# Scan stage: sigmoid gates as a tanh and an affine pass, hand-placed table loads, and a wait of VectorE for GpSimd

## The edit

A gate tile's sigmoid becomes tanh(x/2) into an fp32 buffer and then 0.5 t + 0.5 into the bfloat16 tile, one tile later in ScalarE's list. TensorE takes the bank back when the tanh is done. All of ScalarE's table loads are placed by hand: in the scan stage one set holds tanh and sine, and only a GELU changes it. VectorE's frac(g + 3) waits until both demodulations of group g are done. ScalarE waits for the tables' last products before the stage, as its new buffer lies over the attention masks.

```diff
+        thb = [view(6720 + 512, [512], F32), sgf1]
...
             elif q >= 6:
-                PE.wait_ge(sg_done, q - 5 if q < 10 or q >= 122 else q - 1)
+                PE.wait_ge(th_done, q - 5 if q < 10 or q >= 122 else q - 1)
...
-            PE.wait_ge(sg_done, 128)
+            PE.wait_ge(th_done, 128)
             pe_glu(0)
...
             def pre_dt():
                 A.wait_ge(c2_in, 16)
+                A.preload_act_table_set("exp_and_others")
                 A.activation(out=dtv, in_=C("ldt"), func=AF.Exp).then_inc(tab_act, 1)
+                A.preload_act_table_set("sqrt_and_others")
...
+            def finish(q):
+                n2, mo = q // 8, q % 8
+                A.wait_ge(th_done, q + 1)
+                if n2 >= 2 and mo == 0:
+                    A.wait_ge(sg_out[n2 % 2], 16 * (n2 // 2))
+                A.activation(out=sgo[n2 % 2][:, mo, :], in_=thb[q % 2], func=AF.Identity, scale=0.5, bias=0.5).then_inc(sg_done, 1)
+
             def sig(q):
                 n2, mo = q // 8, q % 8
                 A.wait_ge(gate_done, q + 1)
+                if q >= 2:
+                    A.wait_ge(sg_done, q - 1)
+                A.activation(out=thb[q % 2], in_=gate_bank(q), func=AF.Tanh, scale=0.5).then_inc(th_done, 1)
+                if q >= 1:
+                    finish(q - 1)
                 if mo == 0 and n2 >= 1:
                     store_sg(n2 - 1)
                     if n2 % 2 == 0 and n2 // 2 + 1 < 8:
                         load_h(n2 // 2 + 1)
-                if n2 >= 2 and mo == 0:
-                    A.wait_ge(sg_out[n2 % 2], 16 * (n2 // 2))
-                A.activation(out=sgo[n2 % 2][:, mo, :], in_=gate_bank(q), func=AF.Sigmoid).then_inc(sg_done, 1)
...
             def gelu(q4):
                 A.wait_ge(ycm_done, 8 * q4 + 8)
+                A.preload_act_table_set("gelu_apprx_tanh_and_others")
                 for cb in range(2):
                     A.activation(out=Y[:, cb], in_=Y[:, cb], func=AF.Gelu_apprx_tanh).then_inc(gelu_done, 1)
 
             A.wait_ge(pv_done, 64)
+            A.wait_ge(tab_done, 64)
+            A.preload_act_table_set("silu_and_others")
...
                 if g >= 8 and g % 8 == 0:
                     gelu(g // 8 - 1)
+                    A.preload_act_table_set("silu_and_others")
...
             for q in range(116, 128):
                 sig(q)
+            finish(127)
             store_sg(15)
...
             A.wait_ge(gs_done, 64)
+            A.preload_act_table_set("sigmoid_and_others")
             for q in range(32):
...
         def act_ffn():
+            A.preload_act_table_set("silu_and_others")
...
                 if g + 3 < 32:
+                    DV.wait_ge(gs_done, 2 * g + 2)
                     frac(g + 3)
```

More of the change, by code:

```diff
@@ L281, in build @@
         O_done, ycm_done = sem("O_done"), sem("ycm_done")
-        gate_done, sg_done = sem("gate_done"), sem("sg_done")
+        gate_done, th_done, sg_done = sem("gate_done"), sem("th_done"), sem("sg_done")
         sg_out = [sem("sg_out%d" % k) for k in range(2)]
@@ L600, in S @@
                 if g == 1:
-                    PE.wait_ge(sg_done, 8)
+                    PE.wait_ge(th_done, 8)
                 if g >= 2:
@@ L616, in O @@
                 if g == 0:
-                    PE.wait_ge(sg_done, 10)
+                    PE.wait_ge(th_done, 10)
                 if g >= 2:
```

## The program it belongs to

```python
h = rmsnorm(x, norm1_g)
q, k, v, u, g_attn, g_ssm = split(h @ w_in)          # gates: 2 x 1024 columns
# S5 per direction: h_t = lam_bar * h_{t-1} + b_bar u_t (complex), y = Re(C h) + D u
y = gelu(y); ssm = y * sigmoid(y @ w_glu)
merged = sigmoid(g_attn) * (attn @ w_attn_branch) + sigmoid(g_ssm) * (ssm @ w_ssm_branch)
x = x + merged @ w_out
x = x + (silu(h2 @ w_ffn_gate) * (h2 @ w_ffn_up)) @ w_ffn_down
```

## Where the time went without the edit

| what | us |
|---|---|
| kernel before, median of 3 runs | 1915.89 (1914.94 to 1917.04) |
| profiled execution: span of its slowest core | 1915.9 |
| PE busy / DVE busy / ACT busy / POOL busy in it | 1813.5 / 911.5 / 679.5 / 451.5 |
| scan stage, from the first sums to the last gate | about 430 to 725 |
| start of one regular group's gates to the next, chain of waits | 7.6 (456.50 to 464.12) |
| modulate, one of two a group (L1331) | 0.686 |
| GpSimd: sum (L1519); demodulate d = 0 (L1530), d = 1 (L1533) | 1.493; 1.635, 1.314 |
| scan, one of two a group (L1341) | 1.205 |
| phases: product, one of two (L1316); remainder, one of two (L1321) | 1.218; 0.474 |
| merge: first GLU product (L689) and first branch products (L703) start | 725.69 and 731.19 |

### One profiled run, no edit

One profiled execution on the slowest core, in us unless ns is written; L12 is line 12 of the kernel. 1 busy time (PEld: TensorE's weight loads), 2 busy tenths in 40 slices (PEclk: granted clock), 3 DMA queues, 4 the chain that ended last, 5 costly groups with the idle time before them and its releaser, 6 DMA issues.

```text
span 1915.9 us, 30863 instructions; the slowest of 8 cores (1908.0 to 1915.9 us)
## 1 busy us (share of the span) xinstructions
PE 1813.5 (95%) x10344; PEld 914.9 (48%) x10344; DVE 911.5 (48%) x1443; ACT 679.5 (35%) x1178; POOL 451.5 (24%) x465
## 2 busy tenths in 40 slices
PE   5989799789899899999999999999999999999998
PEld 3656455445555554444444444444444444444443
DVE  4887588638788734655643232322323223232222
ACT  3644498758788751001012121221212112121111
POOL 2000588635454432434330000000000000000000
PEclk9999899899999999999999999999999999999999
DMA  9533423674554467999888120212102021120201
GB/s 234 178 104 99 96 99 115 157 170 146 162 154 136 135 167 216 269 237 284 239 165 163 45 88 23 77 34 76 56 34 88 12 84 49 44 81 16 80 1 55
DMA packets 99083, 223.76 MB, mean 117 GB/s; under 512 B 22392, under 2 KB 57780, under 8 KB 92212
## 3 DMA queue, kind: packets, MB, share of 16 engines
q1 hardware_dynamic: 61012, 153.07, 24.7%
q0 software_dynamic: 24768, 28.88, 10.8%
q10 hardware_dynamic: 13152, 39.85, 5.8%
HBM read 174.07 MB, written 76.01 MB: 131 GB/s over the span
## 4 chain that ended last, share of the span: by engine, by line
PE 82%; issue 4%; DVE 4%; ACT 3%; DMA 3%; POOL 1%; SPq 1%; DVEq 0%; ACTq 0%; POOLq 0%
PE psum L763 16%; PE psum L782 16%; PE psum L768 16%; PE psum L592 9%; PE psum L717 6%; PE psum L703 6%; PE psum L432 2%; PE psum L472 2%; PE psum L689 2%; PE psum L609 1%; DMA arena<-kps 1%; PE psum L475 1%; PE psum L404 1%; SPq L350 1%; DMA tabs<-arena 1%
## 5 line engine op out<-in xcount | busy, mean ns | idle before, releaser
L763 PE MATMUL psum<-arena 128*128 128x512 bf16 x1408 | 332.6, 379 | 1.4 <-DVE arena L1404 1.3
L768 PE MATMUL psum<-arena 128*128 128x512 bf16 x1408 | 332.6, 379 | 0.0
L1440 DVE TENSOR_TENSOR arena<-psum,arena 128x512 bf16<-128x512 f32 x176 | 121.7, 691 | 425.0 <-PE psum L768 416.7
L782 PE MATMUL psum<-arena 128*128 128x512 bf16 x1408 | 305.2, 379 | 0.0
L998 ACT ACTIVATE arena<-psum 128x512 f32<-128x512 f32 x176 | 105.0, 597 | 448.0 <-PE psum L763 446.3
L592 PE MATMUL psum<-arena 128*128 128x512 bf16 x1024 | 234.8, 382 | 18.7 <-ACT arena L921 17.4
L768 PEld LDWEIGHTS psum<-arena 128*128 128x128 bf16 x1408 | 137.8, 98 | 166.1
L782 PEld LDWEIGHTS psum<-arena 128*128 128x128 bf16 x1408 | 137.7, 98 | 166.2
L1557 POOL TENSOR_SCALAR arena<-arena 128x1 f32<-128x1 f32 x64 | 12.1, 190 | 864.4 <-ACT arena L1006 537.4
L763 PEld LDWEIGHTS psum<-arena 128*128 128x128 bf16 x1408 | 136.5, 98 | 161.3 <-issue 2.3
L592 PEld LDWEIGHTS psum<-arena 128*128 128x128 bf16 x1024 | 98.8, 98 | 132.9 <-issue 27.6
(11 more groups left out here) (145 smaller groups left out, 2307.1 us busy)
## 6 DMA issues: line engine op xcount, KB each, us to landing
arena<-x SPq DMA_DIRECT2D x64, 512.0 KB, 6.6
arena<-x2s SPq DMA_DIRECT2D x64, 512.0 KB, 4.3
tabs<-arena SPq DMA_DIRECT2D x16, 1024.0 KB, 4.2
arena<-tabs SPq DMA_DIRECT2D x32, 512.0 KB
sgs<-arena ACTq DMA_DIRECT2D x16, 1024.0 KB, 5.7
arena<-sgs SPq DMA_DIRECT2D x16, 1024.0 KB, 11.3
x2s<-arena ACTq DMA_DIRECT2D x32, 512.0 KB, 8.5
y<-arena SPq DMA_DIRECT2D x32, 512.0 KB, 2.6
```

The costliest lines, as they stand in the source:

```text
L763: ins = PE.matmul(bank(mo % 2), lhsT=wfg[mo // 4][:, k, ms], rhs=hh[:, k, :], start=k == 0, stop=k == 7)
L768: ins = PE.matmul(bank(2 + mo % 2), lhsT=wfu[mo // 4][:, k, ms], rhs=hh[:, k, :], start=k == 0, stop=k == 7)
L782: ins = PE.matmul(bank(4 + half), lhsT=aT[:, mo, sub * 128:(sub + 1) * 128], rhs=wfd[mo // 4][:, mo % 4, half * 512:(half + 1) * 512], sta ...
L1440: DV.tensor_tensor(out=aT[:, mo, :], in0=bank(2 + mo % 2), in1=sgf[mo % 2], op=ALU.mult).then_inc(aT_done, 1)
```

## Timing with the edit

The edit saved 0.71% of the run time.

The changed kernel takes 1902.06 us (median of 4 runs, 1896.12 to 1906.39) beside 1916.47 us for the kernel before (median of 4, 1914.94 to 1918.25). The ratio is 0.9929, 95% interval 0.9913 to 0.9946: 13.6 us less by the ratio, 10 to 17. Executions in which the cores of one die ran at a lower granted clock and took longer are left out of every median and ratio in this document.

What follows compares the result with a forecast made beforehand. TensorE was taken as nearly always busy in the scan stage, with only its wait for ScalarE's sigmoids recoverable. 1915.9 - 9 + 1.7 = 1908.6, stated as 1908.5 us; range 1902 to 1917 us.

Steps and rivals of the forecast that it cites:

- TensorE's bank comes free earlier, though ScalarE is as busy as before: Scan stage: about 70 us of table loads go, 72 us of affine passes come; only the bank's return time moves.
- a waiting term of 17.4 us: TensorE's idle time ahead of the scan stage's gate matmuls spent waiting for ScalarE's sigmoids; about 9 us counted as won.
- the sentence that only this term can be won back: Scan stage: TensorE is nearly always busy, so only its 18.7 us idle ahead of gate matmuls, 17.4 for sigmoids, is recoverable.
- About 1.9 us stay behind each GELU: Scan stage: the reload behind a GELU, with one affine pass ahead of the GELU, still stalls about 1.9 us in three episodes.
- VectorE's wait costs what it gives: Scan stage: VectorE's waiting for GpSimd shortens phase products, 2.56 us a pair beside GpSimd, 0.61 alone; net gain counted zero.
- the ring of modulation, sum, demodulation and phases: Per scan group: 1.4 + 1.5 + 2.95 + 1.5 us, about 7.4, just inside TensorE's 7.6 us period, with two groups of slack.
- The end of the stage loses 1.7 us: Scan stage's end: two affine passes and a 1.28 us load precede the first GLU sigmoid, about 1.7 us lost.

## Afterwards

### Why the prediction was right, and where it was off

The forecast was 1908.5 us, range 1902 to 1917, faster by over 0.2% with a chance of 0.67. The kernel took 1902.06 us (ratio 0.9929, 0.9913 to 0.9946): faster, as forecast, but with almost twice the gain, 13.6 us instead of 7.4. It lies inside the range by 0.06 us, and that is luck: two of its four executions (1896.12 and 1900.24 us) lie below. The direction and the main mechanism were right; the size of what ScalarE's lateness costs was not.

**The main cause is the table loads between ScalarE's sines and sigmoids: they stood ahead of the pass that gives TensorE its bank back.** Two runs show it. With the gates as a tanh in the sine's table set, written in one pass (no affine pass, no wait of VectorE), the stretch from the first gate to the first branch product fell from 335.3 to 317.1 us (waits for transfers taken off in such numbers), 18.2 us. With 52 loads put back into the changed kernel, TensorE's wait for ScalarE rose to 39.8 us and the kernel's time to 1939 us. The changed kernel gives back 3.9 of the 18.2 us: 2.3 for the affine passes and the end of the stage, 1.6 for VectorE's wait; 14.3 remain, and the times show 13.6.

**Point by point.**

- *TensorE's bank comes free earlier, though ScalarE is as busy as before.* Right: ScalarE 679.5 and 674.3 us busy. That order counts and not the sum is shown by two kernels that both have each affine pass right behind its tanh and no load more: with the bank back at the tanh the ratio to the kernel before is 0.9945 (0.9924 to 0.9965), with the bank held until the affine pass is done it is 0.9986 (0.9969 to 1.0003).
- *About 9 us of a waiting term of 17.4 us are won.* The term was right: gaps of 0.5 us and more ahead of the gates went from 19.8 to 10.5 us, mean of six cores, 9.3 us. The step that failed is the sentence that only this term can be won back, that is, taking it for all that ScalarE's lateness costs. Two more terms of it were left out. Gaps too short for an idle row went from 4.0 to 1.0 us; they are the 0.25 us by which each regular group was longer, 7.62 us against 7.36. And the clock: inside gate and scan tiles, where TensorE waits for nobody, 3.3 us were lost before and 0.0 after; on the slowest core the granted clock fell from 2.4 to 1.2 GHz behind idle times of 5.03 and 2.81 us (0.75 and 0.71 of 2.4 GHz on average from 418 to 424 and from 436 to 441 us), and such idle times are gone. Before, the clock fell 19 times on the eight cores in the stretch, 16 times behind a wait for ScalarE and 3 times behind one for a transfer, as the 5.03 us were. 9.3, 3.0 and 3.3, less 1.6 at the stage's end, make 14.0 of the 14.3 us found. How much of the clock's 3.3 us comes back in every execution is open: in the changed kernel's profiled execution no core lost clock in the stretch, but with the bank returned later, with the affine pass right behind its tanh, and with the wait alone in the old kernel, 2.9, 2.9 and 3.5 us were lost to it.
- *About 1.9 us stay behind each GELU.* Right: 1.81 us. Not foreseen were 1.14 us two groups later, where VectorE's wait makes the sines late; without the wait this interval took 8.05 us instead of 8.64.
- *VectorE's wait costs what it gives, as the ring of modulation, sum, demodulation and phases takes 7.4 us and stays inside TensorE's period.* Nearly right. The ring took 7.27 us from one sum of GpSimd to the next (440.45 to 447.72 us), just inside the new period of 7.36. In the changed kernel without it the ratio is 0.9918 (0.9903 to 0.9934), the same within the intervals; put alone into the kernel before it cost 4.8 us (1.0025, 1.0014 to 1.0036). A group of 7.8 us did show there, by late phases that push the sines and their loads; not in the changed kernel.
- *The end of the stage loses 1.7 us to two affine passes and a load.* Right: last gate to first branch product went from 6.7 to 8.3 us.

The last rows of the changed kernel's stage (timeline) show that loss: TensorE idles 1.53 us for the first GLU sigmoid, where the kernel before had run its first 16 GLU matmuls without a gap.

```profile
704.87 1.28 ACT L993 ACT_TABLE_LOAD   x1 [0.49 <-ACT arena L926]
...
706.90 1.89 PE L690 MATMUL psum<-arena 128*128 128x512 bf16 x8 [1.53 <-ACT arena L998]
```

Where the affine pass stands is not shown to matter. Right behind its own tanh instead of one tile later, with the bank still back at the tanh, the kernel took 1905.3 us (ratio 0.9945, 0.9924 to 0.9965), an interval that overlaps the changed kernel's. Its stretch was 4.4 us longer, but TensorE's gaps ahead of the gates were the same, 11.7 and 11.5 us. The rest is mostly lost clock, 2.9 us. The clock fell eight times behind waits for transfers, which that execution had more of (4.9 us against 0.6), and twelve times behind the stalls at a GELU, which had grown from 1.81 to 2.02 us.

The Trainium skill, "ScalarE: Activation LUTs", section "Table sets: the hidden batching unit", advises to batch activations by set and not by function. The traces agree: swapping the sigmoid for a function of the sine's set took 18.2 us away. Its section "What ACT_TABLE_LOAD costs" gives 1283 ns a load, which every trace here shows, and 2.66 us for a switch with its drain; here a switch took 1.31 us from the end of the sine to the start of the sigmoid, and the measurement decides.

### What to carry to other kernels

Where a helper engine returns a buffer to the engine that sets the end, count what stands between the request and the return, not the helper's busy time: here 70.8 us of extra passes behind the return cost about 2 us, and 70 us of loads ahead of it cost 18. Return the buffer at the first pass: held until the second one, right behind the first, it cost 6.4 us more. The idle rows here left out gaps of a quarter microsecond and what the clock loses behind a stall; compare the period of a repeated group with the sum of its matmuls as well. A wait that made VectorE's own products three and a half times shorter brought nothing, as TensorE did not wait for them. And before a few microseconds between two kernels are put down to an edit, take the waits for transfers and the lost clock apart from the gaps that the edit can make.

### What the runs showed of the hardware

- A load of the table set that is already there costs as much as any: 26 and 26 such loads took 1283 ns each, 66.8 us.
- VectorE's product (128x256, fp32 to int32) took 1219 ns beside GpSimd and 350 ns once it waited for it; GpSimd's two demodulations took 1635 and 1314 ns beside it, and 1634 and 1277 ns without. VectorE paid nearly all of it. The Trainium skill, "Advanced Engine Details and Errata", section "Mode Summary", says that VectorE's second port is shared with GpSimd and that both may block each other. The traces agree: VectorE lost 869 ns a product, GpSimd 37 ns in its second demodulation.
- The granted clock fell from 2.4 to 1.2 GHz behind idle times of 5.03 and 2.81 us in the kernel before (0.75 and 0.71 on average from 418 to 424 and from 436 to 441 us), and stayed at 1.00 in the changed kernel's windows, whose longest idle times of TensorE were 1.81 us. With the affine pass right behind its tanh the stalls at a GELU took 2.02 us or a little more, and behind 12 of 24 of them, on eight cores, the clock fell. One core of that run, though, waited 3.09 us for a transfer and kept 2.4 GHz.
- TensorE's waits for the scan tables' transfers ranged from 0 to 9.2 us from core to core among kernels whose transfers are the same. Part of the spread of the changed kernel's times (1896 to 1906 us) may come from it; that was not shown.
